# A hybrid decoder layer on eight cores: step order remade, and x tiles interleaved with weight chunks in one DMA queue

## The edit

The semaphores for the x tiles of stage 0 become their own. GpSimd's queue opens with weight chunk 0, the low-rank weights, and then x tiles 2 to 4 (indices 1 to 3) in turn with chunks 1, 4 and 5; nothing in it waits for the first x tile any more. The x tiles of stage 0 are all scaled by VectorE instead of two each by VectorE and GpSimd. The two key chunks of stage 0 are computed tile by tile, as the first two gates were. The transpose of the decode conv state moves behind the tile work. The lists of all four engines and of SyncE are reordered over the whole kernel.

```diff
+        x0_in = [tally("x0_in%d" % t, 16) for t in range(4)]
@@ x_home
-            if i == 1:
-                return (X[4], X[5], ng, fg)[t], x1_in[t]
+            if i < 2:
+                return ((X[4], X[5], ng, fg)[t], x1_in[t]) if i else (X[t], x0_in[t])
@@ TensorE
+            def gate_tile(h, t, at=None):
+                proj_tile(at, C_G + h, t, dve_gate, "sg", 0, h)
+
+            def key_tile(p, t, at=None):
+                proj_tile(at, C_K + p, t, dve_low, "kt", 0, p)
...
             burst(18, "burst0", at=0)
-            d_conv_in(at=1)
-            x_transpose(0, 0, at=2)
-            burst(6, "burst1", at=3)
-            low_tile(0, at=4)
+            x_transpose(0, 0, at=1)
+            burst(6, "burst1", at=2)
+            low_tile(0, at=3)
+            gate_tile(0, 0, at=4)
             x_transpose(0, 1, at=5)
-            burst(5, "burst2", at=6)
+            gate_tile(1, 0, at=6)
+            key_tile(0, 0, at=7)
             low_tile(1)
...
+            low_tile(3)
+            key_tile(0, 3)
+            d_conv_in(at=5)
+            query(0, 1, at=0)
...
+            val(1, 0, at=0)
+            x_transpose(1, 2, at=3)
+            gla(0, 3, at=6)
+            conv(0, 2, 3, at=2)
+            query(1, 0, at=0)
+
+            gate(1, 2, at=3)
+            gate(1, 0, at=5)
+            conv(1, 0, 2, at=4)
+            norm_sum(0, 3, at=1)
+            conv(1, 1, 0, at=2)
+            out(0, 1, 1, at=7)
+            out(0, 1, 0, at=1)
+            out(0, 3, 1, at=6)
+            d_conv("u", at=5)
@@ ScalarE
+            gla_square(0, 3)
+            sigmoid(0, 7, 2)
+            state_bf(0, 3)
             d_x_square()
-            sigmoid(0, 7, 0)
-            val(1, 1)
-            state_bf(0, 2)
+            sigmoid(1, 0, 0)
             d_x_rstd()
...
@@ GpSimd
             def lr_load():
                 e.dma_start(out=w_lr[:].rearrange("p k n -> p (k n)"), in_=w_lr_d).then_inc(lr_in.sem, lr_in.step(0))
-                q.wait_ge(x_in[0], "x", 0, 0)
...
-            carry_in(0, 0)
-            carry_in(0, 1)
+            w_load(0)
             lr_load()
-            w_load(0)
-            x_scale(0, 1)
+            x_load(0, 1)
             w_load(1)
+            x_load(0, 2)
+            w_load(4)
+            x_load(0, 3)
+            w_load(5)
             cb_load()
-            x_scale(0, 2)
-            w_load(4)
-            w_load(5)
             w_load(6)
             w_load(7)
@@ SyncE
             x_load(0, 0)
-            x_load(0, 1)
-            x_load(0, 2)
-            x_load(0, 3)
             d_conv_load()
             d_x_load()
             state_load(0)
```

More of the change, by code:

```diff
@@ L600, in tensor_program @@
+            key_tile(0, 3)
+            d_conv_in(at=5)
+            query(0, 1, at=0)
+            gate_logits(0, 0, at=2)
+            gate_logits(0, 1, at=3)
+            gate(0, 3, at=5)
+            conv(0, 0, 0, at=2)
+            conv(0, 0, 1, at=4)
+            conv(0, 0, 2, at=3)
+            conv(0, 0, 3, at=6)
+            gate(0, 2, at=1)
+            val(0, 1, 0, 2, at=5)
+            val(0, 1, 2, 4)
+            val(0, 3, 0, 2, at=0)
+            val(0, 0, 0, 2, at=7)
             val(0, 0, 2, 4)
-            val(0, 1, 0, 2, at=3)
@@ L602, in tensor_program @@
             val(0, 0, 4, 6)
-            val(0, 1, 2, 4)
+            val(0, 0, 6, 8)
+            val(0, 3, 2, 4)
             val(0, 1, 4, 6)
-            val(0, 0, 6, 8)
-            val(0, 2, 0, 2, at=5)
+            val(0, 1, 6, 8)
+            val(0, 3, 4, 6)
+            val(0, 3, 6, 8)
+            query(0, 0, at=2)
+            conv(0, 1, 1, at=4)
+            score(0, 1, at=3)
+            score(0, 0, at=1)
+            conv(0, 1, 0, at=7)
+            conv(0, 1, 3, at=5)
+            score(0, 2, at=0)
@@ L607, in tensor_program @@
+            conv(0, 1, 2, at=2)
+            conv(0, 2, 1, at=3)
+            gla(0, 0, at=1)
+            key_transpose(at=7)
+            conv(0, 2, 2, at=4)
+            norm_sum(0, 0, at=6)
+            update(0, 0, at=0)
+            val(0, 2, 0, 2, at=2)
             val(0, 2, 2, 4)
@@ L659, in tensor_program @@
[L659 to L675, removed]
@@ L741, in tensor_program @@
[L741 to L757, removed]
@@ L758, in tensor_program @@
[L758 to L771, removed]
-            d_out(at=2)
-            conv(2, 2, 1, at=1)
@@ L840, in tensor_program @@
-            out(3, 1, 0, at=6)
+            score(0, 3, at=7)
+            conv(0, 2, 0, at=6)
+            gla(0, 1, at=5)
+            update(0, 1, at=0)
+            gla(0, 2, at=2)
+            conv(0, 3, 0, at=1)
+            norm_sum(0, 1, at=6)
+            conv(0, 3, 1, at=7)
+            norm_sum(0, 2, at=3)
+            x_transpose(1, 1, at=6)
+            x_transpose(1, 0, at=0)
+            conv(0, 3, 2, at=1)
+            conv(0, 3, 3, at=7)
+            x_transpose(1, 3, at=6)
+            val(1, 0, at=0)
@@ new lines, in tensor_program @@
+            key(1, 1, at=5)
+            gate_logits(1, 1, at=1)
+            gate_logits(1, 0, at=7)
+            out(0, 2, 1, at=3)
+            out(0, 3, 0, at=6)
+            d_gate_logits(at=1)
+            conv(1, 1, 2, at=7)
+            d_gate(at=3)
+            query(1, 1, at=6)
+            out(0, 0, 0, at=1)
+            d_query(at=5)
+            gate(1, 3, at=2)
+            d_conv("c", at=6)
+            d_key(at=1)
+            conv(1, 0, 1, at=0)
+            d_score(at=5)
+            key(1, 0, at=7)
@@ new lines, in tensor_program @@
+            d_conv_out(at=6)
+            d_val(at=1)
+            score(1, 3, at=3)
+            score(1, 0, at=7)
+            conv(1, 3, 1, at=2)
+            d_conv("z", at=6)
+            gate(1, 1, at=5)
+            conv(1, 0, 0, at=1)
+            val(1, 1, at=7)
+            score(1, 2, at=6)
+            val(1, 3, at=1)
+            update(1, 0, at=5)
+            val(1, 2, at=0)
+            conv(1, 2, 1, at=7)
+            conv(1, 2, 2, at=1)
+            update(1, 1, at=5)
+            score(1, 1, at=0)
@@ new lines, in tensor_program @@
+            conv(1, 2, 0, at=4)
+            gla(1, 1, at=0)
+            conv(1, 1, 1, at=5)
+            norm_sum(1, 1, at=4)
+            out(0, 2, 0, at=7)
+            conv(1, 3, 0, at=3)
+            d_key_transpose(at=4)
+            gla(1, 0, at=1)
+            d_conv("b", at=5)
+            conv(1, 0, 3, at=7)
+            d_update(0, 1, at=4)
+            norm_sum(1, 0, at=0)
+            d_update(0, 0, at=6)
+            d_read(0, at=5)
+            gla(1, 2, at=3)
+            gla(1, 3, at=7)
@@ new lines, in tensor_program @@
+            conv(1, 3, 2, at=0)
+            d_read(1)
+            d_update(1, 1, at=4)
+            val(2, 0, at=6)
+            conv(1, 3, 3, at=2)
+            d_update(1, 0, at=1)
+            val(2, 3, at=6)
+            norm_sum(1, 2, at=0)
+            conv(1, 1, 3, at=1)
+            d_update(2, 1, at=4)
+            d_update(2, 0, at=6)
+            conv(1, 2, 3, at=0)
+            norm_sum(1, 3, at=1)
+            val(2, 1, at=3)
+            low(2, at=0)
+            d_update(3, 1, at=1)
@@ new lines, in tensor_program @@
+            d_read(2)
+            conv(2, 1, 1, at=4)
+            gate_logits(2, 0, at=6)
+            gate_logits(2, 1, at=3)
+            gate(2, 0, at=0)
+            d_update(3, 0, at=7)
+            gate(2, 1, at=6)
+            out(1, 2, 0, at=3)
+            out(1, 0, 1, at=2)
+            d_read(3)
+            out(1, 3, 1, at=1)
+            d_gla()
+            query(2, 0, at=7)
+            d_norm_sum(at=0)
+            out(1, 3, 0, at=3)
+            out(1, 1, 0, at=2)
+            d_out(at=6)
@@ new lines, in tensor_program @@
+            conv(2, 1, 2, at=1)
+            key(2, 1, at=0)
+            gate(2, 3, at=7)
+            query(2, 1, at=5)
+            conv(2, 2, 1, at=3)
+            val(2, 2, at=2)
+            out(1, 0, 0, at=6)
+            gate(2, 2, at=0)
+            out(1, 2, 1, at=5)
+            key(2, 0, at=7)
+            conv(2, 1, 0, at=2)
+            score(2, 0, at=6)
+            score(2, 1, at=5)
+            out(1, 1, 1, at=7)
+            conv(2, 3, 3, at=0)
+            update(2, 1, at=2)
@@ new lines, in tensor_program @@
+            update(2, 0, at=6)
+            conv(2, 0, 1, at=5)
+            conv(2, 0, 0, at=7)
+            gla(2, 1, at=1)
+            conv(2, 2, 0, at=4)
+            norm_sum(2, 1, at=6)
+            conv(2, 3, 0, at=7)
+            conv(2, 0, 3, at=5)
+            score(2, 2, at=2)
+            conv(2, 3, 1, at=6)
+            score(2, 3, at=4)
+            gla(2, 0, at=7)
+            val(3, 0, at=3)
+            gla(2, 2, at=1)
+            norm_sum(2, 0, at=4)
+            gla(2, 3, at=2)
@@ new lines, in tensor_program @@
+            conv(2, 2, 3, at=3)
+            norm_sum(2, 3, at=4)
+            conv(2, 0, 2, at=6)
+            conv(2, 2, 2, at=4)
+            val(3, 1, at=7)
+            conv(2, 3, 2, at=2)
```

(380 more changed lines are left out.)

864 lines of the change are left out of this document (256 added, 608 removed).

## What the kernel has to compute

```python
h = rmsnorm(x, norm_gain)
proj = jnp.einsum('bld,dn->bln', h, w_in)
q, k, v, g_gla, gk_lr, u, b_gate, c_gate, g_conv = jnp.split(proj, SPLIT_IDX, axis=-1)
gk = jax.nn.log_sigmoid(gk_lr @ w_gk_up + b_gk) / 16          # per-token decay
o, S_new = gla_chunked(q, k, v, gk, S0)                       # S_t = diag(a_t) S_{t-1} + k_t^T v_t, o_t = q_t S_t
o = rmsnorm(o, gla_norm_gain) * jax.nn.silu(g_gla)
hc = c_gate * u
hp = jnp.concatenate([conv0, hc], axis=1)
yc = b_gate * sum(conv_w[j] * hp[:, j:j + L] for j in range(3)) * jax.nn.silu(g_conv)
out = x + jnp.einsum('blm,md->bld', jnp.concatenate([o, yc], axis=-1), w_out)
y = rmsnorm(out, final_norm_gain)
```

## The kernel as it stood

| | before |
|---|---|
| time, median of 3 runs | 337.59 us (335.33 to 339.45) |
| the profiled execution | 336.52 us, span 335.0 us |
| spans of the 8 cores | 325.6 to 335.0 us |
| TensorE busy | 306.4 us (91%) |
| VectorE, ScalarE, GpSimd busy | 65%, 59%, 26% |
| granted clock of the cores, mean | 0.961 to 0.982 |
| DMA, mean over the span | 42.93 MB, 128 GB/s |

### Profiler output for the unedited kernel

One profiled execution on the slowest core, in us unless ns is written; L12 is line 12 of the kernel. 1 busy time (PEld: TensorE's weight loads), 2 busy tenths in 40 slices (PEclk: granted clock), 3 DMA queues, 4 the chain that ended last, 5 costly groups with the idle time before them and its releaser, 6 DMA issues.

```text
span 335.0 us, 6261 instructions; the slowest of 8 cores (325.6 to 335.0 us)
## 1 busy us (share of the span) xinstructions
PE 306.4 (91%) x1935; PEld 150.6 (45%) x1935; DVE 217.2 (65%) x311; ACT 198.9 (59%) x431; POOL 88.7 (26%) x129
## 2 busy tenths in 40 slices
PE   6499999997399999999998998999979999999991
PEld 2264445454144546445543443444433444444551
DVE  5255433298085784887973865855995474779784
ACT  3509534780677828887556455775863367764654
POOL 2499010044230002031970420300351004123200
PEclk9789999999789999999999999999998999999998
DMA  6979999999640038656163075725660034201014
GB/s 163 194 103 150 163 166 217 241 175 201 163 94 2 19 135 297 162 139 173 42 155 59 16 162 200 219 89 197 157 157 33 2 95 165 102 2 63 3 63 189
DMA packets 33632, 42.93 MB, mean 128 GB/s; under 512 B 14456, under 2 KB 23296, under 8 KB 33344
## 3 DMA queue, kind: packets, MB, share of 16 engines
q1 hardware_dynamic: 28128, 30.42, 32.0%
q0 software_dynamic: 5184, 11.77, 21.0%
q10 hardware_dynamic: 288, 0.35, 0.3%
HBM read 38.10 MB, written 10.95 MB: 146 GB/s over the span
## 4 chain that ended last, share of the span: by engine, by line
PE 52%; DMA 24%; issue 5%; POOL 5%; ACT 4%; SPq 4%; DVE 4%; ACTq 0%; DVEq 0%; POOLq 0%
PE ps L311 28%; PE ps L420 13%; DMA X<-x_all 8%; DMA w_v_bf<-w_v_l 7%; PE ps L346 4%; DMA da<-conv_in 3%; DMA gla_s<-X 2%; PE ps L442 2%; POOL w_in_bf L2136 2%; DMA hT<-xs 2%; DMA y<-X 2%; DMA X<-gla_in 2%; POOL X L2203 1%; POOL ks L2195 1%; SPq L2408 1%
## 5 line engine op out<-in xcount | busy, mean ns | idle before, releaser
L311 PE MATMUL ps<-hT,w_in_bf 128*128 128x512 bf16 x752 | 173.8, 383 | 2.4 <-DMA hT<-xs 2.0
L311 PEld LDWEIGHTS ps<-hT,w_in_bf 128*128 128x128 bf16 x752 | 72.6, 99 | 87.1 <-issue 9.1
L858 ACT ACTIVATE junk<-X 128x1024 bf16<-128x1024 f32 x30 | 31.5, 1051 | 33.2 <-DMA X<-x_all 17.6
L1644 DVE SCALAR_TENSOR_TENSOR fb<-hp,idp_sb,fb 128x512 f32<-128x512 f32 x32 | 28.9, 905 | 9.6 <-ACT fb L1010 8.7
L346 PE MATMUL ps<-w_v_bf,hT 128*128 128x512 bf16 x128 | 31.9, 395 | 0.2 <-DMA w_v_bf<-w_v_l 0.2
L1668 DVE TENSOR_TENSOR X<-ps,X 128x512 f32<-128x512 f32 x30 | 20.6, 687 | 16.1 <-PE ps L420 15.7
L420 PE MATMUL ps<-w_out_bf,mixG 128*128 128x512 bf16 x120 | 30.8, 379 | 0.0
L420 PE MATMUL ps<-w_out_bf,mixC 128*128 128x512 bf16 x120 | 30.8, 379 | 0.0
L944 ACT ACTIVATE fs<-ps 128x512 f32<-128x512 f32 x32 | 18.7, 591 | 16.2 <-PE ps L311 14.3
L2178 POOL COPY carry<-hp 128x2 f32<-128x2 f32 x16 | 6.5, 407 | 80.6 <-DVE hp L1631 80.6
L2183 POOL TENSOR_TENSOR fb<-fb,fs 128x512 f32<-128x512 f32 x16 | 21.6, 1353 | 23.0 <-DVE fb L1644 18.8
(11 more groups left out here) (175 smaller groups left out, 426.4 us busy)
## 6 DMA issues: line engine op xcount, KB each, us to landing
X<-x_all SPq DMA_DIRECT2D x25, 512.0 KB, 4.8
y<-X SPq DMA_DIRECT2D x15, 512.0 KB, 2.7
w_in_bf<-w_in_l POOLq DMA_DIRECT2D x24, 256.0 KB, 20.9
w_out_bf<-w_out_l POOLq DMA_DIRECT2D x2, 1024.0 KB, 50.8
X<-gla_in SPq DMA_DIRECT2D x8, 256.0 KB, 4.8
gla_s<-X SPq DMA_DIRECT2D x8, 256.0 KB, 3.8
w_v_bf<-w_v_l POOLq DMA_DIRECT2D x4, 256.0 KB, 20.5
X<-x_all POOLq DMA_DIRECT2D x2, 512.0 KB, 33.5
```

The costliest lines, as they stand in the source:

```text
L311: ins = e.matmul(out=b[:], lhsT=w_in[:, c, kc, :], rhs=HT[i % 2][:, kc, :], start=(kc == 0), stop=(kc == KC - 1))
L858: e.activation(out=junk[:], in_=src[:], func=AF.Square, accum_out=st[:, n, 0:1]).then_inc(act_norm.sem, act_norm.step("sum", *name))
L1644: e.scalar_tensor_tensor(out=dst[:], in0=HP[j % 2][:, k:k + 512], scalar=cw, in1=src[:], op0=ALU.mult, op1=ALU.add).then_inc(dve_conv.sem, ...
```

## Expected

The prediction took TensorE to bound the kernel (busy 306.4 of 335.0 us), with transfers the next limit. It summed 337.6 - 3 + 0.6 - 5.4 = 329.8, so 330 us, range 323 to 338.

## On the chip

New time over old: 0.963, so faster.

| | before | after |
|---|---|---|
| time, median | 337.59 us (335.33 to 339.45) | 325.43 us (324.06 to 325.98) |
| ratio to before | | 0.963, 95% interval 0.953 to 0.973 |
| span of the profiled core | 335.0 us | 322.5 us |
| mean span of the 8 cores | 330.6 us | 320.2 us |
| TensorE busy | 306.4 us | 303.5 us |

A forecast was written before the change was run, and what follows sets the result against it.

The forecast's parts named there:

- the opening: Start of the kernel: one queue filled from the start and no wait for x tiles save 3 us.
- the wait: TensorE's 7.4 us wait for a ScalarE state copy behind the decode tile's squares: 2 us left, 5.4 won.
- the later stages: Stages after the decode tile's wait: only reordered at 90 to 100% busy, so nothing counted.
- the keys by tile: Two key chunks of stage 0 computed tile by tile: 0.6 us more on TensorE, an estimate.
- The half on the transfers: First 20 us: 5.8 us of transfer time unused at DMA share 0.71; half of it, 3 us, expected back.
- The side road to slower: Late x tiles starve TensorE (3 us), decode wait returns whole, later waits add 1 to 2: 342 us; slower by over 1%: 0.12.

## Looking back

### Why the prediction came out inside its range, and which steps of it missed

**The time.** 330 us was predicted, with 323 to 338 as the range; 325.4 us was measured, faster by 3.7%. The direction and the range held, but the opening was counted too high (3 us), the wait too low (5.4 us) and the later stages at nothing. That the first error offset part of the other two is luck.

**The main cause: the decode tile's place in the engines' orders.** The decode tile's load lands late: ScalarE could begin on it at 86.8 us before, at 85.7 in the change and at 86.2 in the change with that step moved back, on the slowest core of each (over all cores from 80.5 to 86.8, from 83.3 to 87.2 and from 83.8 to 86.7). Before, ScalarE stood at the squares of that tile in front of two state copies of stage 0, so TensorE stood too, for 7.4 us on the slowest core and 3.9 to 7.4 us on the eight. The change puts the squares behind all of stage 0's copies and gives TensorE other work until the tile is ready. With that one line of ScalarE moved back into the otherwise unchanged new kernel, the time was 336.0 us, 1.002 of before, where the change has 0.966: 12 us, the whole gain. TensorE then waited 12.2 us in one piece on the slowest core, 10.4 on the mean core, against 5.2 on the mean core before; so the 12 us price the wait in the new order. In the old order, freeing every engine of the decode tile gave about 7 us by itself (below).

**The wait was mis-sized: 5.4 us counted, about 8 measured.** The prediction left 2 us of the wait in place; nothing of it was left. And it took a wait for worth its own length. TensorE ran at 1.2 GHz when it took up work again at 89.4 us, and eight value matmuls took 3.41 us there instead of 1.73. With the four attention matmuls ahead of them (1.01 us instead of 0.44) and the eight projection matmuls behind them (1.86 instead of 1.73) that makes about 2.4 us, an estimate from these rows. So the wait cost near 10 us on the slowest core; the slowest core of the change was 0.6 us behind that of before at 20% of the columns and 9.5 us ahead at 28%. Over the eight cores the lead of the change grew from 0.3 us just before the wait's place to 8.3 us behind it.

**The opening was mis-sized: 3 us counted (less 0.6 for the keys by tile), 0.1 to 1.8 measured.** The prediction took the arrival of the values' weights as what TensorE waits for next. The half on the transfers was right: the DMA share of the first 20 us rose from 0.71 to 0.88, which makes 3.4 us of transfer time, and the values' weights, landed at 45.9 before, were in by about 43 us (issued from 10.7 to 12.3, at most 30.9 under way). But TensorE had hardly waited for them: it reached the values' first matmul at 42.61 before, and its wait for the last part was 0.23 us. In the change it reached them at 42.38, in both with the same eleven chunks behind it. The rows, before and then after:

```profile
42.61 3.24 PE L346 MATMUL ps<-w_v_bf,hT 128*128 128x512 bf16 x14
46.08 2.32 PE L346 MATMUL ps<-w_v_bf,hT 128*128 128x512 bf16 x10 [0.23 <-DMA w_v_bf<-w_v_l]
```
```profile
42.38 6.48 PE L353 MATMUL ps<-w_v_bf,hT 128*128 128x512 bf16 x24
```

The first x tile was transposed some 4 us sooner, as forecast (at 9.72 instead of 13.89 us). What that won went again: the wait for the conv state turned into waits for scaled x tiles, 4.3 us, and for a weight chunk, 1.2 us; TensorE ran at half clock behind those gaps; and from 36 to 48 us it was granted 0.81, where the old kernel had 0.81 from 32 to 36 us and 0.97 to 1.00 after:

```profile
20.00:24.00 4.00, 4.00 (x48) 0.62 1.08 158
...
36.00:40.00 4.00, 4.00 (x16) 0.81 1.09 175
40.00:44.00 4.00, 4.00 (x17) 0.81 1.07 164
```

The 0.6 us for the keys by tile was worked out from no row. In the change 40 matmuls of 128 columns took 2.34 us at full clock, which makes 1.87 us for a chunk by tile against 1.73 us for one in eight matmuls of 512 columns: 0.3 us for two chunks.

On the chip of a second measurement every core had full clock from 32 to 50 us, and there the change stood at 16% of its matmul columns at 64.8 us, a kernel with the old opening at 66.6. On a third chip the new opening (in the change with the squares moved back) was 0.8 us ahead of the old one. Putting the x tiles back on their old queue left the time the same within 1 us (ratio 0.968 beside 0.966), and ten filler matmuls that kept the clock full from 12 to 24 us changed nothing (0.965). No kernel put the whole old opening back into the change.

**Opening and wait did not add up.** The prediction summed them. But the load's landing hardly moves with what TensorE wins ahead of it, and what is won there is lost in front of it, as long as something that TensorE needs stands behind the tile. In the change with the squares moved back TensorE came to its stop at 75.6 us instead of 81.9, waited 12.2 us instead of 7.4, and took up work at 87.8 instead of 89.4. About half of the 6.3 us at the stop is progress; the rest is work not yet done (19.8% of the columns instead of 20.9%, some 3 us). On the mean core work went on at 86.8 us there and at 86.4 in the kernel before, so none of that progress was left. This is read from one execution each on two chips.

**One part alone was enough only when every engine was freed.** In the kernel before, with its old opening and queues, moving the tile's steps on ScalarE, GpSimd and TensorE gave nothing (1.003): VectorE then stood 6.9 us at its multiply of the same tile, in front of a convolution mix that TensorE needed. With that moved behind the residual adds as well the ratio was 0.990, and with the multiply put ahead of a residual add that itself waited for TensorE, 0.978 (0.968 to 0.989), about 7 of the 11.5 us that the change has by its ratio of 0.966. The interval reaches from a third of the gain to nearly all of it, so the share of the opening and the later stages stays open within that.

**The later stages were left out of the sum, and gave 2 us.** On the mean core the lead went from 8.3 us to 10.4 us there. The old kernel's row

```profile
250.12 2.78 PE L311 MATMUL ps<-hT,w_in_bf 128*128 128x512 bf16 x8 [1.96 <-DMA hT<-xs]
```

shows one such place: a wait of 1.96 us, and eight matmuls in 2.78 us instead of 1.89 behind it. Waits of 1.7 us for the queries and 1.6 us for the decode keys went too, and new ones came (1.5, 1.2, 1.0 and 0.7 us). The steps differ in order, so this split is good to a few us. It is read from the traces; no kernel isolated it, so which of the reorderings earned the 2 us stays open.

**The side road to slower, 342 us,** asked that the x tiles land late and the decode tile's wait return. Part of it happened: ScalarE began the squares of the last x tile at 19.3 us instead of 12.8. But TensorE had the tiles before it to work on, and the second half did not happen.

**The load itself.** It is 512 KB, and such x loads of SyncE's queue took 4.8 us in the median over the kernel before; this one took 15.08 us, while GpSimd's queue still had two output weight loads of 1 MB under way and the DMA share stood at 0.99 to 1.03. The page "DMA: Bandwidth & Descriptors" of the Trainium skill (section "SWDGE vs HWDGE vs iDMA") says that each DMA engine takes turns between the queue that GpSimd writes and the hardware queues; a load slowed threefold beside a full queue agrees with that, though no run here took the weights away. It does not tell the whole: in the change GpSimd's queue had moved its last packet at 81.1 us and the tile still landed at 85.7. SyncE's own queue also had two state loads and, from 76.9 us before, a gain load of 512 KB beside it. What held the tile stays open.

**The granted 0.81.** The page "TensorE: Matmul & The Clock Gate" of the Trainium skill (section "Part 1: The HAM clock gate") tells of a limit of 13/16 of the clock when three or more cores of a die run dense matmuls. The 0.81 from 36 to 48 us is that figure, and it came alike on the four cores of that die (0.81 to 0.82; 0.92 on the other four). But on the slowest core it stood for about that stretch only, in a kernel that kept TensorE busy for 303.5 us, and on another chip the same kernel showed 1.00 there. For this kernel the measurement decides: a mean granted clock of 0.976 to 0.988 over the cores.

### What to carry to other kernels

A load whose landing does not move with the engines' progress is a barrier for every engine that has a step on it in its order: list all of these engines and what stands behind the step on each, since freeing three of four gave nothing. Gains ahead of such a barrier and the wait at it don't add; and a wait of TensorE long enough for its clock to fall is to be counted with the slow matmuls behind it (here 7.4 us became near 10).

### What the hardware showed that I had not expected

- The clock behind a gap: after 7.45 us without work TensorE ran at 0.50 and came back only around 94 us; after a gap of 1.96 us late in the kernel eight matmuls took 2.78 instead of 1.89 us, and behind a wait of 2.1 us, in the old kernel with VectorE's multiply behind all four residual adds, the granted clock was 0.67 over a stretch of 4 us. Yet gaps of 1.53 and 1.17 us in the change's later stages left it at 1.00.
- A full clock in the opening bought nothing at the end: 0.50 became 1.00 from 16 to 20 us, and the time stayed at 323.3 us.
- An earlier issue brought the decode tile little: issued at 67.95 us, in the change with the squares moved back, it took 18.19 us, and issued at 71.66 us, before, 15.08 us; it landed at 86.1 and 86.7 us. On the mean of the cores it was issued at 68.7 and 70.9 us, and ScalarE began on it at 85.2 and 83.9 us. Within the kernel before it did move: on the core that issued it at 67.04 us ScalarE began at 80.45.
